# Mix product of a decoder block with 512 moving columns and weight units of four K chunks

**Trace summary.** One profiled execution on the slowest core, in us unless ns is written; L12 is line 12 of the kernel. 1 busy time (PEld: TensorE's weight loads), 2 busy tenths in 40 slices (PEclk: granted clock), 3 DMA queues, 4 the chain that ended last, 5 costly groups with the idle time before them and its releaser, 6 DMA issues.

```text
span 1297.5 us, 21249 instructions
## 1 busy us (share of the span) xinstructions
PE 1252.0 (96%) x8627; PEld 709.1 (55%) x8627; DVE 579.4 (45%) x1120; ACT 293.2 (23%) x524; POOL 14.2 (1%) x38
## 2 busy tenths in 40 slices
PE   9999999999999999999999999999999999999996
PEld 8999999999983343334433333333333333343332
DVE  5898999986955232322322222232222222232231
ACT  5444444445641010111101110011001010011011
POOL 1000000000000000000000000000000000000000
PEclk9999999999999999999999999999999999999999
DMA  9553453355799999999999999999999999999995
GB/s 356 196 189 136 165 182 139 139 187 207 266 407 423 427 430 429 433 429 431 430 429 432 429 432 432 432 431 431 433 429 432 433 432 431 430 433 425 427 429 223
DMA packets 29097, 467.47 MB, mean 360 GB/s; under 512 B 4442, under 2 KB 5386, under 8 KB 6652
## 3 DMA queue, kind: packets, MB, share of 16 engines
q1 hardware_dynamic: 29051, 466.82, 86.2%
HBM read 465.17 MB, written 1.64 MB: 360 GB/s over the span
## 4 chain that ended last, share of the span: by engine, by line
PE 66%; DMA 31%; DVE 2%; issue 0%; ACT 0%; DVEq 0%; SPq 0%; POOL 0%; POOLq 0%
PE pb L914 19%; PE pb L646 18%; PE pb L941 10%; DMA work<-in_w_gate_up 9%; DMA split_w<-in_w_gate_up 7%; DMA work<-in_w_down 4%; DMA late_w<-in_w_down 4%; DMA split_w<-in_w_down 4%; PE pb L971 3%; DMA late_w<-in_w_gate_up 2%; PE pb L864 2%; PE pb L807 2%; PE pb L587 1%; PE pb L733 1%; PE pb L735 1%; PE pb L734 1%
## 5 line engine op out<-in xcount | busy, mean ns | idle before, releaser
L1811 DVE TENSOR_SCALAR work<-pb 64x512 f32<-64x512 f32 x64 | 43.7, 683 | 522.0 <-PE pb L921 520.9
L914 PE MATMUL pb<-work,ubuf 128*64 128x512 f32 x1024 | 230.9, 604 | 14.2 <-DMA work<-in_w_gate_up 14.2
L646 PE MATMUL pb<-parts,whi 128*128 128x272 f32 (+1 forms) x1248 | 204.1, 285 | 0.0
L646 PEld LDWEIGHTS pb<-parts,whi 128*128 128x128 f32 x1248 | 172.4, 188 | 2.8 <-issue 2.8
L914 PEld LDWEIGHTS pb<-work,ubuf 128*64 128x64 f32 x1024 | 74.8, 139 | 158.2 <-issue 145.4
L1333 DVE TENSOR_TENSOR wlo<-work,whi 128x1024 fp32r<-128x1024 f32 x104 | 126.5, 1223 | 31.0 <-ACT whi L1074 30.2
L1074 ACT ACTIVATE whi<-work 128x1024 fp32r<-128x1024 f32 x104 | 109.9, 1061 | 107.2 <-PE pb L646 84.4
L914 PE MATMUL pb<-split_w,ubuf 128*64 128x512 f32 x544 | 119.9, 593 | 6.6 <-DMA split_w<-in_w_gate_up 6.6
L646 PE MATMUL pb<-parts,wlo 128*128 128x272 f32 (+1 forms) x624 | 126.1, 283 | 0.0
L941 PE MATMUL pb<-work,ubuf 128*64 128x512 f32 x544 | 123.6, 596 | 0.7 <-DMA work<-in_w_down 0.2
L914 PE MATMUL pb<-late_w,ubuf 128*64 128x512 f32 x480 | 107.5, 601 | 8.0 <-DMA late_w<-in_w_gate_up 8.0
(11 more groups left out here) (272 smaller groups left out, 1232.4 us busy)
## 6 DMA issues: line engine op xcount, KB each, us to landing
work<-in_w_gate_up SPq DMA_DIRECT2D x27, 4096.0 KB, 29.7
late_w<-in_w_gate_up SPq DMA_DIRECT2D x14, 4096.0 KB, 30.5
work<-in_w_down SPq DMA_DIRECT2D x13, 4096.0 KB, 29.0
split_w<-in_w_gate_up SPq DMA_DIRECT2D x13, 4096.0 KB, 30.8
work<-in_w_in SPq DMA_DIRECT2D x39, 1024.0 KB, 4.8
late_w<-in_w_down SPq DMA_DIRECT2D x6, 4096.0 KB, 27.3
split_w<-in_w_down SPq DMA_DIRECT2D x6, 4096.0 KB, 29.1
work<-in_w_gate_up SPq DMA_DIRECT2D x10, 2048.0 KB, 20.9
```

Source lines behind the costliest of these rows:

```text
L646: ins = pe.matmul(pb[:, bank + j, 0:TALL - t0], w[:, x, k * UNIT + j * P:k * UNIT + (j + 1) * P], of, start=first and w is whi and of is x ...
L914: ins = pe.matmul(pb[u * SLOTS:(u + 1) * SLOTS, bank, :], xT[:, 2 * i + k, :], w[:, k, u * HID:(u + 1) * HID], start=(i == 0 and k == 0), ...
L1811: dve.tensor_scalar(hg, pb[0:SLOTS, 4 + s, :], LIMIT, None, ALU.min).then_inc(min_rdy, 1)
```

**Timings so far.**

- time, median of 3 runs: 1298.55 us (1297.69 to 1299.77)
- the profiled execution, span: 1297.5 us
- PE busy: 1252.0 us (96%)
- DVE, ACT busy: 579.4 us (45%), 293.2 us (23%)
- HBM read: 465.17 MB, 360 GB/s over the span
- mix product, first to last matmul start: 350.7 to 376.6 us

**Computes.**

```python
def token_mixer(h, w_in, ..., w_mix_out):
    ...
    merged = jax.nn.sigmoid(g_a) * y_conv + jax.nn.sigmoid(g_b) * y_ret
    return merged @ w_mix_out            # 272 x 1024 times 1024 x 1024

def reference(x, meta_tokens, ...):
    h = jnp.concatenate([meta, x], axis=1)
    h = h + token_mixer(rmsnorm(h, norm_mix_w[0]), ...)
    h = h + moe_ffn(rmsnorm(h, norm_ffn_w[0]), w_router[0], b_router[0], w_gate_up[0], ...)
    return rmsnorm(h, norm_final_w)[:, N_META:]
```

**Change tried.** The mix weights are laid out as units of four K chunks by 512 columns: units 0 and 1 are the two K halves of the left 512 columns, 2 and 3 those of the right. Tile 0 and the left half of tile 1 are multiplied 512 columns at a time; the right half of tile 1 is still done as two quarters of 256 columns. `mix_done` now counts five steps: two halves of tile 0, the left half of tile 1, and its two last quarters. The waits for weight parts and token parts stand in front of single K chunks. The expert loads that waited for each unit of tile 1 now wait in two pairs, for the left half and for the last quarter.

```diff
             for n in range(UC):
-                sp.wait_ge(mix_done, UC + n + 1)
+                if n % 2 == 0:
+                    sp.wait_ge(mix_done, 3 + n)
                 one_of_four(2, 0, (0, 2, 1, 3)[n])
                 one_of_four(3, 0, n)
...
-            def mix(t, n, k0, k1, kind, start=False, stop=False):
-                u, bank = LMIX + n, LAST_Q if t and n == 3 else 2 * t + n // 2
-                if kind == "hh":
-                    pe.wait_ge(mh_done, (k1 + 1) // 2)
-                    pe.wait_ge(m_hi, 2 * u + 2)
...
+            def mix(t, half, k0, k1, kind, bank, c0=0, c1=512, start=False, stop=False):
                 for k in range(k0, k1):
+                    n, c = 2 * half + k // 4, k % 4 // 2
+                    u = LMIX + n
+                    if kind == "hh":
+                        pe.wait_ge(mh_done, k // 2 + 1)
+                        pe.wait_ge(m_hi, 2 * u + c + 1)
+                    if kind == "lh":
+                        pe.wait_ge(ml_done, k // 2 + 1)
+                    if kind == "hl":
+                        pe.wait_ge(m_lo, 2 * u + c + 1)
                     tok = mlo[:, k, t * P:(t + 1) * P] if kind == "lh" else mhi[:, t, k, :]
-                    w = (ringlo[:, place(u)[0], k * UNIT:(k + 1) * UNIT] if kind == "hl" else
-                         mix_hi(n, k // 4)[:, k % 4 * UNIT:(k % 4 + 1) * UNIT])
-                    ins = pe.matmul(pb[:, bank, n % 2 * UNIT:(n % 2 + 1) * UNIT], tok, w, start=start and k == k0,
+                    w = (ringlo[:, place(u)[0], k % 4 * 512:(k % 4 + 1) * 512] if kind == "hl" else
+                         mix_hi(n, c)[:, k % 2 * 512:(k % 2 + 1) * 512])
+                    ins = pe.matmul(pb[:, bank, c0 % 512:c0 % 512 + c1 - c0], tok, w[:, c0:c1], start=start and k == k0,
                                     stop=stop and k == k1 - 1, skip_group_check=True)
                 return ins
...
+            for kind in ("hh", "lh", "hl"):
+                mix(0, 0, 0, KC - 2, kind, 0, start=(kind == "hh"))
+            for kind in ("hh", "lh"):
+                mix(0, 0, KC - 2, KC, kind, 0)
+            mix(0, 0, KC - 2, KC, "hl", 0, stop=True).then_inc(mix_done, 1)
+            mix(0, 1, 0, KC, "hh", 1, start=True)
+            mix(0, 1, 0, KC, "lh", 1)
+            mix(0, 1, 0, KC, "hl", 1, stop=True).then_inc(mix_done, 1)
             pe.wait_ge(b_free, 50)
...
+            mix(1, 0, 0, KC, "hh", 2, start=True)
+            mix(1, 0, 0, KC, "lh", 2)
+            mix(1, 0, 0, KC, "hl", 2, stop=True).then_inc(mix_done, 1)
+            turn_h2(1, 0, 0, 4)
+            turn_h2(2, 0, 4, 8)
+            mix(1, 1, 0, KC, "hh", 3, 0, 256, start=True)
+            mix(1, 1, 0, KC, "lh", 3, 0, 256)
+            mix(1, 1, 0, KC, "hl", 3, 0, 256, stop=True).then_inc(mix_done, 1)
+            turn_h2(3, 1, 0, 4)
+            pe.wait_ge(wr_rdy, 1)
+            router(1, 0, 0, 4)
+            router(2, 0, 4, 8)
+            mix(1, 1, 0, KC, "hh", LAST_Q, 256, 512, start=True)
...
+            mix(1, 1, 0, KC, "hl", LAST_Q, 256, 512, stop=True).then_inc(mix_done, 1)
...
+def wide_units(w):
+    n = w.shape[2] // 512
+    return w[0].reshape(-1, 4, P, n, 512).transpose(3, 0, 2, 1, 4).reshape(-1, P, 4 * 512)
...
-    for name in ("w_in", "w_conv_out", "w_ret_out", "w_mix_out"):
+    for name in ("w_in", "w_conv_out", "w_ret_out"):
         tables[name] = mixer_units(np.asarray(inputs[name]))
+    tables["w_mix_out"] = wide_units(np.asarray(inputs["w_mix_out"]))
```

More of the change, by code:

```diff
@@ L569, in _ @@
                 rsqrt(stat[:, 6 + t:7 + t], stat[:, 3 + t:4 + t], 1).then_inc(pow_done, 1)
-            pool.wait_ge(mix_done, 2 * UC)
+            pool.wait_ge(mix_done, 5)
             pool.memset(ysb, 0.0).then_inc(y_rdy, 1)
@@ L791, in gather_first @@
                 return ins
-            def mix(t, n, k0, k1, kind, start=False, stop=False):
-                u, bank = LMIX + n, LAST_Q if t and n == 3 else 2 * t + n // 2
-                if kind == "hh":
-                    pe.wait_ge(mh_done, (k1 + 1) // 2)
-                    pe.wait_ge(m_hi, 2 * u + 2)
[L799 to L802, removed]
-                for k in range(k0, k1):
+            def mix(t, half, k0, k1, kind, bank, c0=0, c1=512, start=False, stop=False):
+                for k in range(k0, k1):
+                    n, c = 2 * half + k // 4, k % 4 // 2
[7 more added lines that the diff above has]
+                        pe.wait_ge(m_lo, 2 * u + c + 1)
                     tok = mlo[:, k, t * P:(t + 1) * P] if kind == "lh" else mhi[:, t, k, :]
-                    w = (ringlo[:, place(u)[0], k * UNIT:(k + 1) * UNIT] if kind == "hl" else
-                         mix_hi(n, k // 4)[:, k % 4 * UNIT:(k % 4 + 1) * UNIT])
-                    ins = pe.matmul(pb[:, bank, n % 2 * UNIT:(n % 2 + 1) * UNIT], tok, w, start=start and k == k0,
+                    w = (ringlo[:, place(u)[0], k % 4 * 512:(k % 4 + 1) * 512] if kind == "hl" else
+                         mix_hi(n, c)[:, k % 2 * 512:(k % 2 + 1) * 512])
+                    ins = pe.matmul(pb[:, bank, c0 % 512:c0 % 512 + c1 - c0], tok, w[:, c0:c1], start=start and k == k0,
                                     stop=stop and k == k1 - 1, skip_group_check=True)
@@ L811, in _ @@
             pe.wait_ge(a_free, 50)
[L812 to L822, removed]
@@ L823, in _ @@
-            pe.wait_ge(b_free, 50)
[L824 to L841, removed]
+            for kind in ("hh", "lh", "hl"):
+                mix(0, 0, 0, KC - 2, kind, 0, start=(kind == "hh"))
@@ new lines, in _ @@
+            turn_h2(1, 0, 0, 4)
[8 more added lines that the diff above has]
+            mix(1, 1, 0, KC, "hh", LAST_Q, 256, 512, start=True)
+            turn_h2(4, 1, 4, 6)
+            mix(1, 1, 0, KC, "lh", LAST_Q, 256, 512)
@@ L843, in _ @@
+            pe.wait_ge(route, 1)
+            pe.matmul(pb[:, 0, 0:NE], before[:, :], mask[:, 0, :], start=True, stop=True,
+                      skip_group_check=True).then_inc(rank_done, 1)
+            mix(1, 1, 0, KC, "hl", LAST_Q, 256, 512, stop=True).then_inc(mix_done, 1)
             router(3, 1, 0, 4)
@@ L1699, in _ @@
             weigh_router()
-            residual(2, 0, 0, 0, 512)
-            residual(4, 0, 1, 512, 1024)
+            residual(1, 0, 0, 0, 512)
+            residual(2, 0, 1, 512, 1024)
             variance(0, P, 4)
-            residual(6, 1, 2, 0, 512)
+            residual(3, 1, 2, 0, 512)
             dve.wait_ge(sq_done, 5)
@@ L1706, in _ @@
             rest_of(0, rest, 1)
-            residual(7, 1, 3, 512, 768)
+            residual(4, 1, 3, 512, 768)
             choose(0)
@@ L1711, in _ @@
             shift(0)
-            residual(8, 1, LAST_Q, 768, 1024)
+            residual(5, 1, LAST_Q, 768, 1024)
             dve.wait_ge(sq_done, 6)
```

**Effect.** Change in run time: +0.13%.

The changed kernel took 1301.28 us, median of 18 runs (1299.04 to 1302.40). The kernel before took 1299.41 us in 18 runs (1296.69 to 1301.64). The ratio is 1.0013 with a 95% interval of 1.0007 to 1.0019, so it is slower by about 1.7 us. The profiled execution of the changed kernel has a span of 1299.5 us, against 1297.5 us.

What follows compares the result with a forecast made beforehand. TensorE bounds the mix product, the weight stream the expert stage behind it. Idle stream of +1.4 - 0.7 = +0.7 us, perhaps less, with TensorE's 1.4 us saving lost, gave 1299.1 us, range 1297.3 to 1301.3.

Steps and rivals of the forecast that it cites:

- A pair of matmuls becomes one and saves 0.020 us, 1.4 us in all: Mix product: two 256-column matmuls (0.234 us) become one of 512 (0.215 us); 72 pairs save 1.4 us of TensorE.
- The new order brings no new wait on TensorE: Mix product: the high and low parts of the second and fourth unit, needed earlier, are ready in time.
- The hole grows by 1.4 us because the loads wait for the half: Weight stream, share 0.72: loads let go near 364.9 us now wait for the half, ending near 366.3; 1.4 us more idle.
- The second hole closes: Weight stream, 386 to 392 us, share 0.88: this 0.7 us hole closes because the first expert frees a buffer 1.4 us earlier.
- The stream does not run dry between the two bursts of loads: Weight stream: the last two load pairs leave near 375.5 us, just ahead of the first four draining near 378.
- strongest way to a slower end: Weight stream near 376 us runs dry between the two load bursts for some 2 us more; time 1302 us.
- +1.4 - 0.7: Idle weight stream in us: first hole grows by 1.4, second hole of 0.7 closes; net +0.7, perhaps less.
- Idle stream counts one for one, time won on TensorE does not: Expert stage, bounded by the weight stream: TensorE's 1.4 us are lost waiting for weights; only stream idle time counts.

**Why the prediction was nearly right in time and wrong in some of its steps.**

The prediction said 1299.1 us and most likely no change beyond 0.2%; the kernel took 1301.28 us, 0.13% slower, 0.02 us inside the upper end of the range of 1297.3 to 1301.3 us. That it fell inside owes something to luck. The change was put at about 0.55 us over 1298.55 us, a median of three runs, and cost 1.87 us between the medians of 18 runs each (1.6 us between the means); the other 0.9 us of the difference is the base, whose median of 18 runs is 1299.41 us.

The main cause of the slower time: a weight unit now holds four K chunks of a whole half and is read until that half is nearly done, and the loads into its buffers wait for the half in pairs; so the first 1 MB expert loads are let go at 368.0 us instead of 364.9 us, and the weight stream, which sets the end, runs dry for longer. From 352 to 420 us it moves 389 instead of 401 GB/s, 0.82 MB or 1.9 us of stream less, and the span of the profiled execution grows by 2.0 us (between the means of 11 and 27 executions run side by side it grows by 1.55 us). With only the pairing of loads put into the kernel before, and no wide product, the time rose by 1.0 us (0.4 to 1.6). With the wide products kept, each unit finished early and the loads let go by each unit, the span was back at that of the kernel before (means 1297.40 and 1297.42 us) and the time 1.6 us below that of the changed kernel. The spans of the changed kernel and of the kernel with only the loads paired differ by 0.7 us (-0.4 to 1.7), so whether the pairing is all of it is not shown.

**A pair of matmuls becomes one and saves 0.020 us, 1.4 us in all: wrong.** (From the prediction's own rows, 0.233 less 0.215, it is 0.019 us and 1.3 us.) 512 columns take 0.233 us and 256 take 0.117 us (16.76 us for 72 and 16.80 us for 144), so the instructions are halved and nothing is saved. The step that failed is the price, taken from the experts' product at 0.215 us for 512 columns. That product is another operation: plain float32, two records in the trace for one product, with 64 stationary columns going in turn to the upper and lower half of the output. A row of the kernel before shows that its pace cannot be carried over; it is a float32 product of 256 columns with 128 stationary ones (chain that ended last, start us, us, what; two records are one product):

```profile
304.76 0.43 PE pb L717 x2
```

So 256 columns took 0.43 us there, and the experts' 512 columns take 0.43 us too (6.87 us for 16 products). The Trainium skill, "TensorEngine Tiling (Array Packing)", section Theoretical Speedup, says that operands of at most 64 columns can run as two tiles, up to twice as fast; these two rows agree. The price had to come from the same operand type and the same number of stationary columns, and there the nearest rows were only the 256-column matmuls themselves: 0.117 us, or 0.456 ns a column.

A rule would have said so without a row of 512. The Trainium skill, "TensorE: Matmul & The Clock Gate", section "Wait — 56ns, not 53.3ns?", gives a bf16 matmul at the full clock its columns over 2.4 GHz and about 2.5 ns more; by that a pair merged saves 2.5 ns, an estimate of 0.2 us for 72 pairs. The trace agrees that the fixed part is small, 0.233 against twice 0.117 us, but its columns cost 0.455 ns, 9% more than 1/2.4 GHz.

**The new order brings no new wait on TensorE: right.** The 72 wide matmuls stand in the chain as one piece of 16.76 us without a gap.

**The hole grows by 1.4 us because the loads wait for the half: the mechanism right, the wait mis-sized.** Without the saving the half ended at 368.0 and not at 366.3 us, so the loads left 3.1 us later and not 1.4. The share of 366 to 371 us fell from 0.82 to 0.48, 1.7 us of idle stream, and 0.76 MB less were moved there, 1.8 us at 431 GB/s.

**The second hole closes: right, for another reason.** Its share rose from 0.88 to 1.02. The prediction closed it because the first expert would start 1.4 us earlier. It started later, at 384.90 instead of 384.62 us; the hole closed because the loads let go late were still arriving: from 352 to 386 us 1.4 MB less had been moved than in the kernel before, over 3 us of stream. The prediction counted 0.7 us given back; the 0.61 MB gained from 386 to 392 us are 1.4 us.

**The stream does not run dry between the two bursts of loads: wrong in part.** The prediction put nothing for this in its sum and named it as the strongest way to a slower end, some 2 us near 376 us. It came at half that size, somewhat later. Up to 379 us the two kernels move the same (426 and 424 GB/s from 371 us on); from 379 to 383 us the changed kernel moves 315 GB/s at a share of 0.93, the kernel before 420 at 1.01, which is 0.42 MB or 1.0 us of stream. The second burst left at 377.18 us, the last load of the first burst landed at 380.5 us (issued at 369.32, 11.2 us to landing); in the kernel before a pair let go at 371.43 us lay between. With only the loads paired, in the old layout, the same 4 us moved 309 GB/s in one profile and 385 in the other. This gap alone does not make the kernel slower: with the wide products kept and the loads let go by each unit, 371 to 386 us lost even more (387 instead of 424 GB/s, 0.55 MB), the closed second hole gave it back (426 instead of 325 GB/s from 386 to 392 us, 0.61 MB), and the span did not grow. What the changed kernel has besides is the longer hole at 366 us. In the terms of the prediction's sum, +1.4 - 0.7, the changed kernel shows about +1.8 and +1.0 and +0.4 (before 366 us) - 1.4.

**Idle stream counts one for one, time won on TensorE does not: right in the main for the stream.** With all eight loads held to the end of the mix the stream lost 10.1 us by 420 us and the span grew by 10.1 us; the time of that kernel rose by 7.6 us (ratio 1.0046 to 1.0075). The small losses agree less closely: 1.9 us of stream against 2.0 us of span in the first profile of the changed kernel and 1.3 against 2.0 in the second, 1.1 against 1.4 and 1.7 against 3.2 in the two with only the loads paired. The part on TensorE stays untested, since no time was won there.

One piece stays open. Of the changed kernel's time, 2.2 us lie outside the span of its core (mean of 29 runs), and 1.75 us in the kernel before (50 runs) and in the one with only the loads paired (23 runs). The kernel with the wide products and the loads let go by each unit has 2.3 us as well (23 runs). So some 0.5 us of the slower time belongs to the wide kernels whatever the loads wait for; the trace covers the span alone and does not show its cause.

**What to carry to other kernels.**

Count columns, not instructions: a matmul's price is taken from a row with the same operand types and the same number of stationary columns, and two float32 products of one kernel differed here twofold per column. When a product is laid out anew, ask first when each buffer is last read, since the loads that refill it may set the end although the product's own time is unchanged. Small differences in a stage that a stream bounds can be placed by the bytes arrived by a fixed time, while the run times of one kernel scatter by 3 to 6 us. But a trace is one execution: two traces of one edit gave 0.48 and 0.75 MB for it, so the size of such a difference is read from the means of many runs.

**What the runs showed of the hardware that was not expected.**

The TensorE clock can fall in this routing stage in some executions of one program. In one of the two profiles of the kernel with wide products whose units are finished one K half after the other, the granted clock fell. Its stretches (length, busy time of PE, PEld, DVE, ACT and POOL, granted clock, DMA share, GB/s):

```profile
376.00:378.00 2.00, 1.89 (x18) 1.78 (x17) 0.92 (x5) 1.39 (x3) 1.54 (x4) 1.00 1.03 393
378.00:390.00 12.00, 12.00 (x53) 9.23 (x54) 5.73 (x18) 4.20 (x8) 0.69 (x2) 0.57 0.77 323
...
386.00:392.00 6.00, 6.00 (x25) 1.93 (x26) 5.55 (x16) 1.80 (x2) 0.00 (x0) 0.80 0.31 104
```

and its first expert products, from TensorE's timeline:

```profile
386.02 8.26 PE L917 MATMUL pb<-late_w,ubuf 128*64 128x512 f32 x32
```

The clock stood at half, the 1.2 GHz level, for most of 378 to 390 us, behind small router products and transposes with one short wait in 376 to 378. This execution had begun the mix 1.8 us earlier than the other profile of the same program (349.05 against 350.88 us by the chain), yet its first expert started 1.4 us later (386.02 against 384.58 us), and the stream, with no load left in flight from 389 to 391 us, had a share of 0.31 from 386 to 392 us. It took 1302.23 us, where the median of the 12 runs is 1299.65. Part of the scatter of 3 to 6 us among the runs of one kernel may be of this kind, which is not shown; only the profiled executions show their stretches.

The split float32 products of the mix ran at 0.455 ns a column at 256 and at 512 columns alike, with the granted clock full.
